# The second layer's adaLN modulation: products on TensorE or products on VectorE, with TensorE summing over partitions

## The edit

The 24 pieces of layer 1 no longer go to TensorE or through SyncE's queue. Pool's queue loads them, and VectorE multiplies each by the column of `cs` that belongs to its rows (one value per partition) and adds it to an accumulator: two accumulators, one per stream, for the first third; one, for the latent stream, for the others. At the end of a third TensorE sums the accumulator over its 128 partitions, with a stationary matrix that has a single column of ones (`stream_ones`). The first third takes three ring slots while `qkv` of layer 0 runs (two for pieces, one for a sum; 6 slots are left to the ring); its eight adds are hung at eight of the sixteen projection steps. The two other thirds are loaded in half pieces of 512 KB into two free places and added in the first four of the six sets of the gates, two halves behind each of the four token tiles. Copies, turns and the rows of layer 1 move to the gates and to the third expert. The order of layer 0's thirds stays.

```diff
+ADD_STEPS = [0, 1, 2, 3, 5, 7, 8, 10]
+ADD_SETS = {0: 1, 1: 1, 2: 2, 3: 2}
...
-        ADA_LATER = [(0, 1), (0, 2), (1, 0), (1, 1), (1, 2)]
...
-        for n in range(8 * len(ADA_LATER)):
-            at = n if n < QKV_TURNS else QKV_TURNS + (n - QKV_TURNS) * 9 // 4
...
+        for n in range(16):
+            ada_due[n] = {"products": (0, 1 + n // 8, n % 8)}
+        for k, n in enumerate(ADD_STEPS):
+            ada_due[n]["add"] = k
...
+            def ada_sums(third):                                   # TensorE
+
+                b = begin(("ada", 1, third))
+                pe.wait_ge(ones_set, 3)
+                pe.wait_ge(ada_added, adds(third))
+                used = ada_streams(third)
+                for s in used:
+                    for g in range(4):
+                        ins = mm(psum[32 * g:32 * g + 32, b, :], stream_ones[:, s, :],
+                                 ada_sum(third, s)[:, 512 * g:512 * g + 512], s == used[0], s == used[-1])
+                end(ins, b)
...
+            def load_pieces():                                     # Pool's queue
+
+                for k in range(KT):
+                    if k < 2:
+                        pool.wait_ge(*lent[LENT_PIECES[k]])
+                    else:
+                        pool.wait_ge(ada_added, 2 * k - 2)
+                    pool.dma_start(ring[:, LENT_PIECES[k % 2], :], w_ada[1, k * P:(k + 1) * P, 0:2048]) \
+                        .then_inc(ada_landed[k % 2], 16)
+
+            def load_halves():
+
+                for i in range(32):
+                    third, h = 1 + i // 16, i % 16
+                    k, j = divmod(h, 2)
+                    if i >= 2:
+                        pool.wait_ge(ada_added, 16 + i - 1)
+                    pool.dma_start(half_piece[i % 2], w_ada[1, k * P:(k + 1) * P,
+                                                            third * 2048 + 1024 * j:third * 2048 + 1024 * j + 1024]) \
+                        .then_inc(half_landed[i % 2], 16)
...
+            def add_products(third, k, w, cols):                   # VectorE
+
+                for s in ada_streams(third):
+                    a, c_k = ada_sum(third, s)[:, cols], cs[:, k, s:s + 1]
+                    if k == 0:
+                        ins = V_.tensor_scalar(a, w, c_k, None, ALU.mult)
+                    else:
+                        ins = V_.scalar_tensor_tensor(a, w, c_k, a, ALU.mult, ALU.add)
+                    ins.then_inc(ada_added, 1)
+
+            def add_piece(k):
+
+                dve.wait_ge(ada_landed[k % 2], 16 * (k // 2 + 1))
...
+                add_products(0, k, ring[:, LENT_PIECES[k % 2], :], slice(0, 2048))
+
+            def add_halves(third, m):
...
+                for h in (2 * m, 2 * m + 1):
+                    i = 16 * (third - 1) + h
+                    k, j = divmod(h, 2)
+                    dve.wait_ge(half_landed[i % 2], 16 * (i // 2 + 1))
+                    dve.wait_ge(ada_added, 16 + i)
+                    add_products(third, k, half_piece[i % 2], slice(1024 * j, 1024 * j + 1024))
```

More of the change, by code:

```diff
@@ L53 @@
 QKV_NEXT = [("P", 1, 2), ("N", 0), ("P", 1, 3), ("N", 1)] + QKV_STEPS[6:]
+LENT_PIECES, LENT_SUM = (0, 1), 2
+ADD_STEPS = [0, 1, 2, 3, 5, 7, 8, 10]
+ADD_SETS = {0: 1, 1: 1, 2: 2, 3: 2}
 EARLY_SPLITS = 2
@@ L129, in trunk @@
         small = sb("small", [P, 96])
+        stream_ones = sb("stream_ones", [P, 2, 32])
         stats = sb("stats", [P, 4, 2, 6])
@@ L259, in trunk @@
         act_step = sem("act_step")
-        pool_step = sem("pool_step")
+        ada_landed = [sem(f"ada_landed{j}") for j in (0, 1)]
+        ada_added = sem("ada_added")
+        half_landed = [sem(f"half_landed{j}") for j in (0, 1)]
+        ones_set = sem("ones_set")
         block = es.enter_context(nc.Block())
@@ L271, in trunk @@
         last_in = {}
+        lent = {}
         ring_order = list(range(RING))
@@ L350, in unit_base, with ada_sum, ada_streams, adds @@
             return 32 * (2 * l + s) if l == 0 else 64
-        ADA_LATER = [(0, 1), (0, 2), (1, 0), (1, 1), (1, 2)]
+        ADA_ORDER = [(0, 0), (0, 1), (1, 0), (0, 2), (1, 1), (1, 2)]
         QKV_TURNS = 16
         ada_due = {}
-        for n in range(8 * len(ADA_LATER)):
-            at = n if n < QKV_TURNS else QKV_TURNS + (n - QKV_TURNS) * 9 // 4
[L360 to L366, removed]
+        for n in range(16):
+            ada_due[n] = {"products": (0, 1 + n // 8, n % 8)}
+        for k, n in enumerate(ADD_STEPS):
+            ada_due[n]["add"] = k
+        for which, at, turn_at in (((0, 1), 7, 9), ((1, 0), 14, 15), ((0, 2), 15, 17)):
+            ada_due.setdefault(at, {})["move"] = which
+            ada_due.setdefault(turn_at, {})["turn"] = which
+        ada_due[14]["sum"] = 0
+        ada_due.setdefault(19, {})["rows"] = 0
+        def ada_sum(third, stream):
+            if third:
+                return PR[:, 2048 * (third - 1):2048 * third]
+            return ring[:, LENT_SUM, :] if stream else PR[:, 0:2048]
+        def ada_streams(third):
+            return (0, 1) if third == 0 else (1, )
+        half_piece = [A[:, 12288:13312], W[:, 2560:3584]]
+        def adds(third):
+            return {0: 16, 1: 32, 2: 48}[third]
         def row_tiles(l):
@@ L523, in ada_products, with lend_slots, take_back @@
                     free(n, ins)
+            def ada_sums(third):
[8 more added lines that the diff above has]
+                end(ins, b)
+            def lend_slots():
+                for s in LENT_PIECES + (LENT_SUM, ):
+                    ring_order.remove(s)
+                    lent[s] = freed[last_in[s]]
+            def take_back():
+                for s in LENT_PIECES + (LENT_SUM, ):
+                    n = take(s)
+                    freed[n] = filled_event(("ada", 1, 0)) if s == LENT_SUM else (ada_added, 2 * KT)
+                    ring_order.append(s)
             def ada_turn(l, third):
@@ L533, in ada_rows @@
             def ada_rows(l):
-                pe.wait_ge(mod_cols, 3 * l + 3)
+                pe.wait_ge(mod_cols, 6 if l else 4)
                 b = begin(("adaR", l), bank=TURN_BANK)
@@ L547, in ada_hook @@
                     ada_rows(due["rows"])
+                if "sum" in due:
+                    ada_sums(due["sum"])
                 if "products" in due:
@@ L743, in gates @@
                     freed[m] = freed[m + 1] = event
+                    if l == 0:
+                        if (n, br) == (1, 0):
+                            ada_sums(1)
+                        if (n, br) == (1, 1):
+                            ada_turn(1, 1)
+                            ada_sums(2)
+                        if (n, br) == (1, 2):
+                            ada_turn(1, 2)
                 gates_done[l] = event
@@ L945, in experts @@
                 for e in range(EXPERTS + 1):
+                    if l == 0 and e == 2:
+                        ada_rows(1)
                     if e < EXPERTS:
@@ L984, in _ @@
             ada_turn(0, 0)
+            lend_slots()
             step = QKV_TURNS
@@ L987, in _ @@
                 qkv(l, PE_FIRST + QKV_NEXT if l else FIRST_STEPS)
+                if l == 0:
+                    take_back()
                 for s in streams(l):
@@ L1033, in _ @@
             nc.gpsimd.memset(cs[:, :, :], 0.0).then_inc(zeros_set, 1)
+            nc.gpsimd.memset(stream_ones[:, :, :], 0.0).then_inc(ones_set, 1)
+            pool.wait_ge(ones_set, 1)
+            for s in (0, 1):
+                nc.gpsimd.memset(stream_ones[:, s, s:s + 1], 1.0).then_inc(ones_set, 1)
             nc.gpsimd.memset(eps[:, 0:1], LN_EPS).then_inc(zeros_set, 1)
@@ L1076, in _ @@
                 if l == 0:
-                    pool.wait_ge(slot_filled[1], 32)
+                    pool.wait_ge(slot_filled[3], 32)
                 pool.dma_start(uq, b_w_uq[l].rearrange("(j p) n -> p j n", p=P)).then_inc(proj_par_in, 16)
@@ L1090, in _ @@
                 if l == 0:
+                    load_pieces()
                     store_rows(0)
+                    filled(pool, ("O", 0, 1, 7))
+                    load_halves()
+                    filled(pool, ("ada", 1, 1))
+                    filled(pool, ("ada", 1, 2))
                 filled(pool, ("T", l, 1, 31))
@@ L1126, in ada_move, with ada_rows @@
                 if (l, third) != (0, 0):
-                    filled(act, ("adaT", *divmod(3 * l + third - 1, 3)))
+                    filled(act, ("adaT", *ADA_ORDER[ADA_ORDER.index((l, third)) - 1]))
                 nc.scalar.copy(modrow[:, :], psum[:, b, :]).then_inc(bank_drained[b], 1)
+            def ada_rows(l):
+                b = filled(act, ("adaR", l))
+                if l:
+                    act.wait_ge(mod_stored, 16 * l)
+                nc.scalar.copy(modpair[:, l, :, :, :],
+                               psum[:, b, P:P + 32].rearrange("p (s w k) -> p s w k", s=2, w=2)) \
+                    .then_inc(modpair_ready, 1)
```

(29 more changed lines are left out.)

## What the kernel has to compute

```python
for l in range(DEPTH):                                            # DEPTH = 2
    mod = (jax.nn.silu(c) @ w_ada[l] + b_ada[l])[:, None, :]
    mod_c = (jax.nn.silu(c_ctx) @ w_ada[l] + b_ada[l])[None, None, :]
    sh1, sc1, g1, sh2, sc2, g2 = jnp.split(mod, 6, axis=-1)
    h = x * (1.0 + sc1) + sh1
    lat = project_heads(h, w_in[l], ...)                          # 512 tokens in all: 256 latent, 256 context
    y = mix_latent(lat, cts, ...)                                 # three kinds of attention, gated, projected
    x = layer_norm(ALPHA * x + g1 * y, ln1_g[l], ln1_b[l])
    h = x * (1.0 + sc2) + sh2
    x = layer_norm(ALPHA * x + g2 * expert_choice_ffn(h, ...), ln2_g[l], ln2_b[l])   # 16 experts
    # the context stream goes the same way with mod_c, in the first layer only
```

## Where the time went without the edit

| what | value |
|---|---|
| time, median of 3 | 1789.12 us (1788.36 to 1791.35) |
| the profiled execution's own time, span | 1785.92 us, 1784.1 us |
| PE, DVE, ACT, POOL busy | 1514.6 (85%), 525.2 (29%), 404.7 (23%), 26.1 us (1%) |
| chain that ended last | PE 54%, SPq 21%, DMA 13%, DVE 8%, ACT 2% |
| bytes | 522.81 MB, mean 293 GB/s; 421 GB/s in the experts' slices |
| `w_ada` pieces in the ring | 48 of 1 MB, median 10.8 us from issue to landing |
| VectorE, a subtraction over 128x2048 (`ring_r`, L1639) | x44, mean 2096 ns |
| ScalarE, a cast of 128x2048 (`ring_r`, L1293) | x44, mean 1754 ns |

### One profiled run, no edit

How to read it: one execution, slowest core, us unless ns; L and a number is a source line. 1 busy time by engine, 2 the same in 40 slices (tenths; PEclk the granted TensorE clock), 3 DMA queues, 4 the chain that set the end, 5 groups by cost and what they waited for, 6 DMA issues and landing times.

```text
span 1784.1 us, 23069 instructions
## 1 busy us (share of the span) xinstructions
PE 1514.6 (85%) x9696; PEld 821.8 (46%) x9696; DVE 525.2 (29%) x1093; ACT 404.7 (23%) x867; POOL 26.1 (1%) x49
## 2 busy tenths in 40 slices
PE   6999999999988998899888699999966667676764
PEld 2544446888874342433222364468752333232222
DVE  0224687434552000011010544865630000000003
ACT  1213667222231010201000132764320001000000
POOL 1000000000000000000000100000000000000000
PEclk9999999999998999999999899999978788787777
DMA  9645921323557999999999811035879999999995
GB/s 386 219 176 232 382 89 60 112 77 112 189 212 292 421 421 422 421 422 421 421 421 422 318 43 48 1 118 194 333 312 422 420 421 421 420 420 421 420 421 238
DMA packets 98182, 522.81 MB, mean 293 GB/s; under 512 B 10769, under 2 KB 13089, under 8 KB 42785
## 3 DMA queue, kind: packets, MB, share of 16 engines
q1 hardware_dynamic: 94384, 509.97, 71.3%
q0 software_dynamic: 3392, 10.85, 1.8%
q10 hardware_dynamic: 304, 0.53, 0.1%
HBM read 520.17 MB, written 1.15 MB: 292 GB/s over the span
## 4 chain that ended last, share of the span: by engine, by line
PE 54%; SPq 21%; DMA 13%; DVE 8%; ACT 2%; issue 1%; DVEq 0%; ACTq 0%
PE psum L510 51%; SPq L1007 21%; DMA ring<-in_w_down 8%; DMA ring<-in_w_up 4%; PE psum L555 3%; DMA ring<-in_w_ada 1%; DVE small L1601 1%; ACT hT L1152 1%; DVE X L1632 1%; DVE X L1633 1%; DVE X L1739 1%; DVE PR L1621 1%; DVE stats L1745 0%; DVE psum L1599 0%; DVE small L1603 0%
## 5 line engine op out<-in xcount | busy, mean ns | idle before, releaser
L510 PE MATMUL psum<-ring,A 128*32 128x256 f32 (+1 forms) x1920 | 271.0, 530 | 80.6 <-DMA ring<-in_w_up 43.3
L510 PE MATMUL psum<-A 128*32 128x256 f32 (+5 forms) x1152 | 213.7, 524 | 35.6 <-DMA A<-in_w_up 18.6
L510 PE MATMUL psum<-ring_r,h_hi 128*128 128x512 f32 x704 | 218.8, 392 | 6.9 <-DVE h_lo L1639 5.8
L510 PEld LDWEIGHTS psum<-ring,A 128*32 128x32 f32 (+1 forms) x1920 | 87.0, 133 | 250.0 <-issue 100.4
L1773 DVE TENSOR_TENSOR W<-W,psum 128x512 f32<-128x512 f32 (+1 forms) x32 | 17.8, 555 | 546.6 <-PE psum L510 546.6
L510 PE MATMUL psum<-ring,PR 128*32 128x256 f32 (+1 forms) x1080 | 146.4, 510 | 30.4 <-DMA ring<-in_w_down 30.3
L510 PE MATMUL psum<-ring,hT 128*128 128x512 f32 (+3 forms) x512 | 164.7, 476 | 7.5 <-ACT hT L1152 7.3
L510 PE MATMUL psum<-ring_r,h_lo 128*128 128x512 f32 x384 | 149.9, 390 | 0.0
L510 PEld LDWEIGHTS psum<-ring_r,h_hi 128*128 128x128 f32 x704 | 132.4, 189 | 35.2 <-issue 6.6
L510 PEld LDWEIGHTS psum<-A 128*32 128x32 f32 (+3 forms) x1152 | 70.9, 143 | 124.4 <-issue 57.2
L510 PEld LDWEIGHTS psum<-ring,hT 128*128 128x128 f32 x512 | 86.9, 195 | 73.3 <-issue 69.2
(11 more groups left out here) (194 smaller groups left out, 1453.1 us busy)
## 6 DMA issues: line engine op xcount, KB each, us to landing
ring<-in_w_down SPq DMA_DIRECT2D x93, 1024.0 KB, 25.5
ring<-in_w_up SPq DMA_DIRECT2D x85, 1024.0 KB, 25.3
ring<-in_w_gate SPq DMA_DIRECT2D x80, 1024.0 KB, 25.3
ring<-in_w_ada SPq DMA_DIRECT2D x48, 1024.0 KB, 10.8
A<-in_w_up SPq DMA_DIRECT2D x40, 1024.0 KB, 26.0
A<-in_w_gate SPq DMA_DIRECT2D x38, 1024.0 KB, 26.5
ring<-in_w_in SPq DMA_DIRECT2D x36, 1024.0 KB, 5.1
A<-in_w_down SPq DMA_DIRECT2D x28, 1024.0 KB, 26.2
```

Of the source, the lines that this page charges most:

```text
L510: return nc.tensor.matmul(o, a, b, start=start, stop=stop, skip_group_check=True)
```

## Timing with the edit

The edit cost 1.0% of the run time.

The changed kernel takes 1806.14 us (median; 1805.33 to 1810.58) beside 1788.74 us of the kernel before on the same chip: a ratio of 1.0102, 95% interval 1.0087 to 1.0118, so 17 us slower. The prediction was 1773 us. The profiled execution has a span of 1804.8 us, 20.7 more than before.

A forecast was written before the change was run, and what follows sets the result against it. The prediction took TensorE to bound the kernel where the change acts (busy 44.53 of 45 us in layer 0's attention). Its terms, -25.5 + 4.3 + 5 = -16, took 1789 to 1773 us, 8 times in 10 between 1764 and 1787.

The forecast's parts named there:

- The smaller ring and a late first piece: Projections of layer 0: a late first piece from Pool's queue and the smaller ring together add 3 us.
- Removed products: Attention of layer 0: taking layer 1's 24 modulation pieces off TensorE saves 25.5 us, all on the path.
- The price of a piece: TensorE: each modulation piece takes 1.06 us, from 28 pieces in 29.8 us.
- two groups of P·V with and without products: Latent attention: groups lie 8.85 us apart with products, 7.34 without, taken to show that product time is on the path.
- Sums over partitions: TensorE: 16 added matmuls of 512 columns, shaped like four product pieces, cost 4.3 us.
- VectorE holds the adds: Projections and gates: VectorE has room for about 32 passes near 2.1 us each, 34 us in each stretch.
- The gates: Gates of layer 0: later halves of the split weights add 2 us of waiting.
- The other side as it was told: Projections: late Pool pieces make in-order VectorE hold up TensorE, 4 us per add (32 us), about 1800 us; slower 0.12.
- A shift ahead of the experts lasts to the end: Expert stage: it starts when TensorE releases it, so time won or lost before it should remain at the end.

## Review

### Why the prediction was wrong

The main cause of the measured outcome: three of nine slots were lent out of the weight ring while the projections ran. The remaining six, used in turn, matched the period of the loads (two pieces of weights, four of the modulation), so that every new chunk of weights was loaded only once the chunk before it had been used up. TensorE waited 15.1 us for them. With three slots withheld and nothing else of the change, the kernel before took 1806.73 us, against 1788.74 us: 18.0 us, as much as the whole change loses (17.4 us), whose other gains and losses nearly cancel. With the whole change, but the six slots dealt out so that the next chunk has free ones, it took 1785.76 us, against 1806.14 us.

Point by point:

- **The smaller ring and a late first piece: predicted 3 us; here the prediction failed.** The projections grew by 23.9 us. By the runs: 16.6 us come with the withheld slots alone (10.6 us of waiting for weights, 6.0 us of longer busy time at the lower clock behind the longer waits). Some 2.1 us are the sums over partitions for the two streams. The rest of about 5 us goes with the loads of Pool's queue, which lengthen the landing of one chunk that nothing hides: with six of its eight loads taken away the projections were 5.5 us shorter, and the wait fell from 15.1 to 10.2 us. VectorE did wait 6.0 us for its first piece, but with the slots dealt out otherwise the same adds and loads left TensorE 1.5 us of idle time, so the late piece cost little. The order of the loads could have been read from the kernel: count the pieces between two chunks and compare with the slots. The prediction looked at the count of slots and not at who holds each when its turn comes.
- **Removed products, predicted 25.5 us on the path: 11.0 to 12.4 us. This step failed too.** The price of a piece was right (1.06 us of busy time), and TensorE was busy 44.53 of 45 us in part of the context stream. But a full engine is on the path only until the next one is reached. With the products gone and no adds or sums put in their place, attention fell from 130.0 to 118.9 us, and the whole kernel by 9.2 us. The 17 pieces in the context stream (18.1 us) gave 9.1 us. By the chain of waits VectorE then takes over for much of that stream, with 1.24 us for each of 12 units of attention and 0.98 for 20. The 4 pieces in the latent stream's first branch gave nothing: VectorE's 2.1 us per unit had set the pace there already. The prediction compared two groups of P·V with and without products in one place of the latent stream (8.85 and 7.34 us). Between the two groups with products stand one product (1.0 us) and one turn (0.4 us), and there both are on the path; but only 3 of the 24 pieces lay in that part, where they gave 2.0 us. The prediction took it for the whole attention. In the changed kernel a wait of 3.3 us for VectorE at the start of attention (0.6 before) takes from the gain as well. That VectorE is what bounds the gain is read from the traces; no run made it faster. VectorE's busy time over the whole attention, 95.7 of 130.0 us, would have bounded the gain at 34 us only; the gap per unit had to be read, in each stream.
- **Sums over partitions, predicted 4.3 us: confirmed**, four groups of eight records of about 0.6 us, 1.06 us each. 2.1 us of it lie in the projections and 2.1 us in the gates.
- **VectorE holds the adds: right.** It is busy 64.4 instead of 30.6 us in the projections and 110.5 instead of 73.1 in the gates, and with the slots dealt out by kind 64.4 us of busy VectorE go along with a TensorE that is idle 1.5 of 134 us. The multiply-add of 2048 columns took 2.35 us, the estimate was 2.1; the first one, a multiplication alone, 1.28.
- **The gates, predicted +2 us of waits and 2.1 of sums: +7.2 us.** TensorE's busy time grew by 5.5 us, of which the two sums are 2.1 and two turns of 0.6 us, moved here from attention, 1.2; 1.7 us are added idle time, about the 2 us that were predicted. The chain runs through landings of half pieces there (4.4 and 5.7 us, from 332.6 us on). In two runs that left the gates as they were (slots withheld alone; products left out of attention) the same stretch took 178.8 us, so 1.6 of the 7.2 us may be nothing of the change. How the rest divides was not tested apart.
- **The other side as it was told (VectorE in order, waiting for Pool's pieces at each of eight adds, about 1800 us): the time came near by chance, the mechanism did not.** VectorE waited once, 6.0 us, for a piece in the projections, and 0.1 us in all at the other seven adds.
- **A shift ahead of the experts lasts to the end: right.** From the output projection on, the kernels took 1314.55 and 1315.11 us.

With the main cause taken away, by slots dealt out by kind, the change is worth 3.0 us by the medians (1788.74 to 1785.76; ratio 0.9985, 95% interval 0.9972 to 0.9997). In the profiled executions attention is 12.7 us shorter (129.98 to 117.28), the projections are 3.3 us longer, the gates 5.6, and the part behind them 3.1 (1783.3 - 465.62 = 1317.7 us), for which no run gives a reason. Single executions of one kernel differ by as much as these 3 us, so this split is rough.

### What to carry to other kernels

When slots are taken from a ring that is used in turn, write down for each load which earlier one holds its slot and when that is free: a ring as long as the period of the loads puts each long-held piece on its own predecessor and loads nothing ahead, however much bandwidth there is. Slots given out by how long a piece is held (weights here, passing pieces there) need no more room: with the same six slots they brought back 20.4 us. And before filler work is counted as won when it is taken from a full engine, take it away alone, or read how long the engines behind it take per step.

### What was not expected of the hardware

- A wait costs more than itself on TensorE. With three slots withheld from the kernel before, 10.6 us of idle time came with 6.0 us more of busy time for the same 510 matmul records. After its wait of 3.3 us, which ended at 143.6 us, the granted clock was 0.50 for 3.4 us, 0.60 for the next 3.0 and then 1.00, and sixteen records of 128x512 took 9.98 us, where 7.03 us is their time at full clock. After its wait of 1.0 us, which ended at 101.4 us, the clock stayed at 1.00, and sixteen such records took 7.11 us. The changed kernel behind its wait of 3.3 us, and the kernel before without a wait:

```profile
149.40 10.16 PE L535 MATMUL psum<-ring,hT 128*128 128x512 f32 x16 [3.30 <-DMA ring<-in_w_in]
```

```profile
146.50 7.03 PE L510 MATMUL psum<-ring,hT 128*128 128x512 f32 x16
```

- VectorE's multiplication of 128x2048 fp32 by a value per partition took 1.28 us, and the multiplication with an addition of a second tensor 2.35 us. The first is 4% above what the Trainium skill has, "VectorE: DVE Perf Modes", section "The perf-mode tier table" (1227 ns for an fp32 `tensor_scalar` of 2048 elements in SBUF).
